# Interleaving the DeltaNet tables by head pairs, forming key norms by rows, and reordering the projection of a hybrid decoder layer

## What was changed

- `project_a`: `w_in[2]` is issued by SP right behind the first conditioning columns, ahead of the mask; `split(2)` moves from ahead of x's scaling to its fifth block; the 8 warm-up products go. The keys' squares are taken after blocks 5 and 6, two pairs each, and PE sums them with an 8-column selector as the stationary side and 512 tokens as the moving side, so that the norms lie in 8 rows; ACT takes the root of the rows before it evacuates block 8, and PE turns them with 8 transposes at the end. `columns` stand after blocks 3 and 6 and at the end.
- `prepare`: six plain blocks, eight value blocks, two plain blocks (value blocks begin at tick 96). Tables interleave two head pairs (or the two scalings of the keys) element by element. `blocks` is cut into single transposes, one after each of tiles 4 to 7 and four behind them; all four pairs' `query` work is done at once, 6 ticks later; the substitution starts 16 ticks after the tiles instead of 6, and the keys come at steps 0, 2, 4 and 6. The decay broadcast is 16 DMAs instead of 4. Near the end SP loads ring chunks 0 and 1 into a buffer of their own.
- `recur`: the same number of `load_t` DMAs, with runs in DRAM of 512 B where they were 256 B (inverse, keys) and 2 KB where they were 512 B (value); 8 loads of `q_bd` and `intra` instead of 12; PE reads inverse, keys, query and intra tables with every second element; no weight load by ACT.

```diff
-PREPARED = [("sbk", 0), ("sbk", 1), ("sbk", 2), ("sbk", 3), *(("sbv", i) for i in range(3)), *(("v", h) for h in range(8)), ("sbv", 3)]
+PREPARED = [("sbk", 0), ("sbk", 1), ("sbk", 2), ("sbk", 3), ("sbv", 0), ("sbv", 1), *(("v", h) for h in range(8)), ("sbv", 2), ("sbv", 3)]
...
+        sp.wait_ge(lo_done, 1)
+        sp.dma_start(raw[:, 0], d["w_in"][2]).then_inc(ld[0], 16)
         sp.wait_ge(sum_done, KD)
         sp.dma_start(mask, d["mask"]).then_inc(ld_mask, 16)
...
-        for n in range(N):
+        for n in range(1, N):
...
-        split(2)
         act.wait_ge(step, 2)
         for k in range(KD + 1):
+            if k == PIECE:
+                split(2)
...
+            if n in (B_Q, B_Q + 1):
+                for b in (2 * (n - B_Q), 2 * (n - B_Q) + 1):
+                    if b >= 2:
+                        act.wait_ge(kss_done, b - 1)
+                    act.activation(sq[:, b % 2], g.x_k[:, b], ACT.Square).then_inc(ksq_done, 1)
+            if n == N - 1:
+                act.wait_ge(kss_done, PAIRS)
+                act.wait_ge(hl_done, KD)
+                act.activation(k_rows, ps_ss[0:HEADS], ACT.Sqrt, bias=g.eps[0:HEADS]).then_inc(kstd_done, 1)
             evacuate(n)
-        act.wait_ge(kss_done, PAIRS)
-        act.activation(g.k_std[:], ps_ss[:, 0:TILES * HEADS], ACT.Sqrt, bias=g.eps[:]).then_inc(kstd_done, 1)
+        act.wait_ge(k_turned, 1)
+        act.activation(g.k_std[:], ps_ss[:, 0:TILES * HEADS], ACT.Copy)
...
-        warm_up(WARMING[0])
         columns(SCALE)
-        warm_up(WARMING[1])
+        warm_up(WARMING)
...
+            if n in (B_Q, B_Q + 1):
+                for b in (2 * (n - B_Q), 2 * (n - B_Q) + 1):
+                    pe.wait_ge(ksq_done, b + 1)
...
+                    for c0 in range(0, S, HALF):
+                        mm = pe.matmul(ps_ss[0:HEADS, c0:c0 + HALF], by_head[:, HEADS - 2 - 2 * b:2 * HEADS - 2 - 2 * b],
+                                       sq[:, b % 2, c0:c0 + HALF], start=b == 0, stop=b == PAIRS - 1)
+                    mm.then_inc(kss_done, 1)
+        columns(4)
+        pe.wait_ge(ld_const, 32)
+        pe.wait_ge(kstd_done, 1)
+        for t in range(TILES):
+            mm = pe.transpose(ps_ss[:, t * HEADS:(t + 1) * HEADS], k_rows[:, t * P:(t + 1) * P],
+                              g.const[0:HEADS, C_IDENT:C_IDENT + HEADS])
...
-KEYS_AT, KEYS_COST = {2: 0, 7: 1, 12: 2, 17: 3}, 2500
-QUERY_AT, CROSS_AT = {21: 1, 23: 2, 25: 3, 27: 4}, 24
+KEYS_AT, KEYS_COST = {0: 0, 2: 1, 4: 2, 6: 3}, 2500
+CROSS_AT, QUERY_TICKS = 24, 6
...
-        if t % (TILES // 2) == TILES // 2 - 1:
-            side("blocks", t // (TILES // 2))
-    side("query", 0)
-    dense(SOLVE_WAIT)
+        if t >= TILES // 2:
+            side("blocks", 0, t - TILES // 2)
+    side("query_decay")
+    for i in range(QUADS):
+        side("blocks", 1, i)
+    side("by_column")
+    dense(QUERY_TICKS)
+    side("query")
+    dense(SOLVE_WAIT - QUERY_TICKS)
+    side("ship_query")
...
-SOLVE_WAIT = 6
+SOLVE_WAIT = 16
...
+                    if n == FULL - 3:
+                        for c in range(FIRST_W):
+                            sp.dma_start(g.first_w[:, c], d["w_tail"][c][:, 0:KD * P]).then_inc(g.first_ld[c], 16)
...
+                        for x in range(4):
+                            to = decay[rows, 2 * x:2 * x + 2, t:t + TILES // 2].rearrange("p h t i -> p h (t i)")
+                            src = by_head[x // 2, x % 2].rearrange("d t i -> d (t i)")
+                            sp.dma_start(to, src.partition_broadcast(CHUNK)).then_inc(ld_g[t // (TILES // 2)], 16)
...
-                dve.tensor_tensor(tile.rearrange(by_head, r=2), prod((ps_a, ps_b)[t % 2]), tile.rearrange(by_head, r=2), ALU.mult)\
-                   .then_inc(tile_done, 1)
+                dve.tensor_tensor(by_parity(0), prod((ps_a, ps_b)[t % 2], 0), by_parity(0), ALU.mult)
+                dve.tensor_tensor(by_parity(1), prod((ps_a, ps_b)[t % 2], 1), by_parity(1), ALU.mult).then_inc(tile_done, 1)
...
-    inv, value = (ph.sb(n, [P, T_SLOTS, PAIRS, P]) for n in ("inv", "value"))
-    keys = ph.sb("keys", [P, T_SLOTS, PAIRS, 2, P])
+    inv, value = ph.sb("inv", [P, T_SLOTS, 2, 2, CHUNK, 2]), ph.sb("value", [P, T_SLOTS, PAIRS, P])
+    keys = ph.sb("keys", [P, T_SLOTS, PAIRS, 2, DK, 2])
...
-                sp.dma_start(inv[half, s, :, half], solved[2 * c + t // 4, t % 4, r]).then_inc(ld_t[s], 16)
-                src = d["keys"][halves[c], t].rearrange("j b (w r k) -> r j (b w) k", w=2, r=2)[r]
-                sp.dma_start(keys[:].rearrange("p s b w k -> p s (b w) k")[half, s, :, half], src).then_inc(ld_t[s], 16)
-                src = d["value"][halves[c], t].rearrange("j (b r v) -> r j b v", b=PAIRS, r=2)[r]
-                sp.dma_start(value[half, s], src).then_inc(ld_t[s], 16)
+                to = inv[half, s, :, r].rearrange("p c i d -> p c (i d)")
+                sp.dma_start(to, d["solved"][2 * c + t // 4, :, t % 4, r::2]).then_inc(ld_t[s], 16)
+                to = keys[half, s, :, r].rearrange("p b k w -> p b (k w)")
+                sp.dma_start(to, d["keys"][halves[c], 2 * t + r]).then_inc(ld_t[s], 16)
+                sp.dma_start(value[half, s], d["value"][halves[c], t, r * PAIRS * DV:(r + 1) * PAIRS * DV]).then_inc(ld_t[s], 16)
...
-        for c in range(FIRST_W):
-            load_chunk(act, g, d, c)
...
-                    mm = pe.matmul(ps_m[:, b * P:(b + 1) * P], k_beta[:, s, b], inv[:, s, b], start=True, stop=True)
+                    mm = pe.matmul(ps_m[:, b * P:(b + 1) * P], key_of[:, s, 0, b], inv_of[b][:, s], start=True, stop=True)
```

212 lines of the change are left out of this document (114 added, 98 removed).

## What the kernel has to compute

```python
h = modulate(rmsnorm(x, norm1_w[l]), shift1, scale1)
proj = h @ w_in[l]
...
dn_qkv = jax.nn.silu(causal_dwconv(dn_qkv, dn_conv_w[l]))
beta = jax.nn.sigmoid(dn_b)
g = -jnp.exp(dn_A_log[l]) * jax.nn.softplus(dn_a + dn_dt_bias[l])
...
q = _l2norm(q.astype(f32)) * (dk ** -0.5)
k = _l2norm(k.astype(f32))
decay = jnp.where(incl, jnp.exp(jnp.where(incl, diff, 0.0)), 0.0)
L = jnp.where(strict, jnp.einsum("bhnid,bhnjd->bhnij", kb, kc) * decay, 0.0)
T = lax.linalg.triangular_solve(eye + L, ..., lower=True, unit_diagonal=True)
u = T @ (vc * bc);  w = T @ (kb * exp(gcum))
intra = jnp.where(incl, jnp.einsum("bhnid,bhnjd->bhnij", qc, kc) * decay, 0.0)
def step(state, inp):
    v_new = u_i - w_i @ state
    o = (q_i * exp(g_i)) @ state + a_i @ v_new
    state = state * exp(g_last) + k_dec.T @ v_new
```

## Baseline

| what | value |
|---|---|
| median of 3 runs | 836.98 us (834.7 to 839.19) |
| the profiled execution's own time | 843.04 us |
| its span on the slowest core (core 1) | 841.7 us; the 8 cores 822.4 to 841.7 |
| PE matmul busy | 735.7 us, 87% |
| DVE, ACT, POOL busy | 398.4, 251.8, 60.5 us |
| DMA | 139.56 MB, mean 166 GB/s |

### Profiler output for the unedited kernel

One profiled execution on the slowest core, in us unless ns is written; L12 is line 12 of the kernel. 1 busy time (PEld: TensorE's weight loads), 2 busy tenths in 40 slices (PEclk: granted clock), 3 DMA queues, 4 the chain that ended last, 5 costly groups with the idle time before them and its releaser, 6 DMA issues. The chain is left out here.

```text
span 841.7 us, 11910 instructions; the slowest of 8 cores (822.4 to 841.7 us)
## 1 busy us (share of the span) xinstructions
PE 735.7 (87%) x4754; PEld 638.1 (76%) x4754; DVE 398.4 (47%) x656; ACT 251.8 (30%) x496; POOL 60.5 (7%) x58
## 2 busy tenths in 40 slices
PE   2993998989797799999976799869799998999995
PEld 1792887977576579888856799869246898999994
DVE  1474788432589975254521222213366424754201
ACT  3305433341921212444430012107234202333200
POOL 0001022410000300000012000000133100000000
PEclk9756999679988976899997989979959998999998
DMA  8994177116214510632229999988630296998600
GB/s 218 313 309 149 46 242 234 55 42 149 92 64 150 178 60 25 150 86 66 74 81 230 268 195 200 167 195 330 247 153 1 66 352 248 314 367 275 214 1 26
DMA packets 86710, 139.56 MB, mean 166 GB/s; under 512 B 34560, under 2 KB 59648, under 8 KB 85632
## 3 DMA queue, kind: packets, MB, share of 16 engines
q1 hardware_dynamic: 86368, 137.76, 55.5%
q10 hardware_dynamic: 288, 1.05, 0.4%
HBM read 121.98 MB, written 16.81 MB: 165 GB/s over the span
## 5 line engine op out<-in xcount | busy, mean ns | idle before, releaser
L1060 PE MATMUL prep_ps_s<-h_hi,h_w_hi 128*128 128x512 f32 x256 | 111.0, 434 | 5.0 <-DVE h_w_lo L954 5.0
L1060 PE MATMUL prep_ps_s<-h_lo,h_w_hi 128*128 128x512 f32 x256 | 106.3, 415 | 0.0
L1060 PE MATMUL prep_ps_s<-h_hi,h_w_lo 128*128 128x512 f32 x256 | 105.8, 413 | 0.0
L1915 PE MATMUL tail_ps_b<-tail_h,weights_ring 128*128 128x130 f32 x704 | 83.3, 281 | 2.6 <-DVE tail_h L1869 2.5
L1915 PEld LDWEIGHTS tail_ps_b<-tail_h,weights_ring 128*128 128x128 f32 x704 | 82.0, 195 | 3.9 <-issue 2.5
L1433 PE MATMUL recur_ps_own<-h_own,weights_ring 128*128 128x130 f32 x448 | 61.7, 291 | 8.3 <-DMA weights_ring<-w_tail_dram 8.2
L1060 PEld LDWEIGHTS prep_ps_s<-h_hi,h_w_hi 128*128 128x128 f32 x256 | 51.6, 202 | 18.8 <-DVE h_w_lo L954 5.4
L1433 PEld LDWEIGHTS recur_ps_own<-h_own,weights_ring 128*128 128x128 f32 x448 | 58.1, 206 | 9.0 <-DMA weights_ring<-w_tail_dram 8.7
L904 DVE SCALAR_TENSOR_TENSOR prep_stage<-prep_ps_s,prep_taps,prep_stage 128x511 f32<-128x511 f32 (+2 forms) x48 | 35.9, 749 | 57.9 <-ACT prep_stage L767 29.5
L1060 PEld LDWEIGHTS prep_ps_s<-h_hi,h_w_lo 128*128 128x128 f32 x256 | 51.3, 200 | 12.9
L1060 PEld LDWEIGHTS prep_ps_s<-h_lo,h_w_hi 128*128 128x128 f32 x256 | 51.8, 202 | 10.7
(11 more groups left out here) (259 smaller groups left out, 1224.6 us busy)
## 6 DMA issues: line engine op xcount, KB each, us to landing
weights_ring<-w_tail_dram SPq DMA_DIRECT2D x106, 512.0 KB, 8.8
h_raw<-w_in_dram SPq DMA_DIRECT2D x25, 514.0 KB, 5.0
pa_wa<-w_ada_dram SPq DMA_DIRECT2D x6, 2048.0 KB, 10.4
early_spare<-w_ada_dram SPq DMA_DIRECT2D x8, 512.0 KB, 22.0
pa_wa<-w_ada_dram SPq DMA_DIRECT2D x8, 512.0 KB, 20.8
proj_dram<-prep_stage SPq DMA_DIRECT2D x16, 256.0 KB, 4.0
keys_dram<-prep_ring SPq DMA_DIRECT2D x4, 1024.0 KB, 5.2
value_dram<-prep_ring SPq DMA_DIRECT2D x8, 512.0 KB, 3.9
```

What stands on the lines that cost most here:

```text
L1060: mm = pe.matmul(ps[half][:], w, h, start=q == 0 and i == 0, stop=q == KD - 1 and i == 2)
L1915: mm = pe.matmul(out_of(i, rhs.shape[-1]), g.ring[:, c % RING_T, j * P:(j + 1) * P], rhs[:, n], start=n == 0, stop=n == total - 1)
```

## A guess before measuring

PE was the engine to follow, slowed by waits and half clock, with DMA binding `recur`; -12 - 2 - 16 - 22 = -52 from 843.0 gave 791, as median 785; likeliest 772 to 796, 8 in 10 within 768 to 818.

## Timing with the edit

New time over old: 0.9635, so faster.

The changed kernel takes 806.46 us (median of 4 runs, 803.93 to 810.38) against 837.74 for the kernel before in the same session: ratio 0.9635, interval [0.9587, 0.9684]. That is 31 us faster. I had said 785, so 21 us less of a gain than forecast: outside the 772 to 796 of the likeliest case, inside the range of 768 to 818. The profiled execution took 803.93 of its own (span 802.6, core 3), where the sum of my terms gave 791.

The account below looks back on a forecast made before the run.

Parts of the forecast that it names:

- Front, -12: Start of `project_a`: earlier weight load and less half clock let PE start sooner, -12 us (bounds -8 and -14).
- Keys' norms, -2: In `project_a`: norms in rows cancel out, root and table load leave the stage's end, -2 us (bounds +3, -6).
- `prepare`, -16: In `prepare`: three long stalls and their half-clock stretches go, smaller new waits come, -16 us (bounds -24, -5).
- SP's 16 broadcasts: In `prepare`: 12 more broadcast DMAs hold SP 9 us at most, partly hidden, delaying a store and weight load; 2 us allowed.
- The third key transposition: In `prepare`: a new stall, waiting for the first keys on DVE right behind the low half, 1.7 us.
- First value block: In `prepare`: a new PE stall at the first value block, 1.5 us.
- Beside the value blocks: In `prepare`: substitution beside value blocks loads DVE 5.8 of 6.03 us a unit, with a backlog; 3 us allowed.
- rival 2: In `prepare`: DVE binds beside value blocks, or SP's 16 broadcasts push ACT so tiles come late; -4, whole 797; chance 0.13.
- `recur`, -22: In `recur`: earlier start, tables at 200 GB/s in place of 129, most table waits and half clock go; -22 us (bounds -29, -2).
- The signs I had named: Expected in the new trace: first product, `prepare` waits and end, `recur` pitch, DMA waits under 5 us, `w` matmul 0.28 to 0.30.
- Rival 5: In `recur`: PE's interleaved reads cost more; 833 at twice the pitch (chance 0.02), 882 at three times; slower chance 0.03.
- rival 4: In `recur`: tables are free of cost at 346 GB/s, no wait but the first, whole 780; chance 0.07.

Follow-up runs that it names:

- first experiment: The kernel before with only the load of `w_in[2]` issued ahead of the mask and `split(2)` moved to the fifth block of x; ratio 0.9848.

## Review

### Why the prediction came out as it did

**Front, -12: right in kind, too small.** Measured -13.6 at the first product. Two steps were taken too low: I counted scale columns and warm-up as equal, but with the columns first ACT scales x at 60.51, not 62.65; and I gave half of the 2.4 us of half clock, where the warm-up of 5.47 us reaches up to the first product, so that it starts at full clock. The load alone is worth 10.8 us of it (first experiment).

**Keys' norms, -2: 0.** Each step was near (10.2 us of products: 9.8; PE idle 4.5: 4.3), the small transposes 0.6 in place of 2. The end of the stage gave 0.8 where I said 2. The -4.0 between the first products of `project_a` and `prepare` is thus not the norms', and most of it is the core: as a median over eight cores this stretch fell by 1 us (the kernel before has 94.6 to 99.4 on its cores, the changed one 94.5 to 95.7). In it the full-clock start gives 2.3 us, 12 products in 2.9 us where they took 5.2, and PE's idle time, 8.7 us in the median where it was 6.5, takes that back.

**`prepare`, -16: the step that failed.** The long stalls went as said. The new ones were sized at 10.3 us and are 17.6 (the cores' list of the changed kernel: 3.41 + 2.53 + 2.34 + 1.37 + 0.92 + 3.76 + 1.17 + 2.14), and against the kernel of the first experiment, which has the old `prepare`, the whole stage gave 0 to 3 us:

- SP's 16 broadcasts: allowance 2, measured 3.4 + 2.5. I had priced 12 more issues at 9 us of the queue, rightly, and then believed most of it hidden; the two stores behind them were the ones for which ACT waits. Sending half of them later takes this away.
- Tile 7: 0.9, measured 2.34.
- The third key transposition: 1.7, measured 1.37. The low half, 1.2: no wait.
- First value block: 1.5, measured 3.8 here, 1.3 to 3.9 by core. I put it to DVE. ACT comes later still, behind the blocks' stores in the queue with the keys' stores; with those out of the way DVE's own 1.5 to 2.2 are left, as sized.
- Beside the value blocks: allowance 3 for DVE, measured 0.9 (for ACT) + 1.2 + 2.1. Halving the substitution shortens the last two by 0.4 and 0.8 us and `prepare` by nothing that shows: DVE's load is close, as the 5.8 of 6.03 us had it, but does not set the stage's length.

And the clock: I let 21.5 us of half clock go with the stalls, 10.7 us. In the trace the three stretches are 23.8 us long (6.8, 6.8, 10.2), and they went; behind the new stalls stand 6.8 and 3.4 us. But as much of the half clock of `prepare` stood elsewhere, among the merges, and stays. Windows of both kernels, the half-clock stretches there, two before and two after:

```profile
313.20:326.90 13.70, 13.70 (x53) 12.44 (x53) 10.38 (x11) 4.27 (x6) 0.00 (x0) 0.50 0.14 40
333.70:343.90 10.20, 10.20 (x41) 9.33 (x41) 0.00 (x0) 2.58 (x6) 0.00 (x0) 0.50 0.20 42
328.20:345.30 17.10, 17.10 (x72) 16.03 (x72) 10.94 (x13) 2.35 (x4) 0.00 (x0) 0.50 0.16 41
352.10:362.30 10.20, 10.20 (x44) 9.51 (x44) 0.00 (x0) 2.69 (x6) 0.00 (x0) 0.50 0.01 2
```

PE does not idle in any of the four, though the third begins 1 us behind the stall of 2.14. They cost 12.0 us before and 13.7 after, of 26 and 20 in the whole stage. The forecast left them out. So on this core the stretches behind stalls gave (23.8 - 10.2) / 2 = 6.8 us of the 10.7, and the merges took 1.7 back. `prepare` gave what rival 2 said (-4) or less, by the second of its two causes; of this term a third came at most. The whole fell into the wide range because that range left room for two rivals together, not because this term was right.

**`recur`, -22: the kind right, the rates and the start wrong.** I had split the 185 GB/s of the earlier trace rows by giving the weights the 346 GB/s of the tail, which left 129 for the tables, and had them rise to 200. The trace keeps size and time of every DMA packet, and these say otherwise. Over 100 us from the first `w` on the slowest core, as a rate on all 16 engines: tables 153 GB/s before (packets of 256 B 164, value packets of 512 B 137) and 183 after (512 B 187, 2 KB 178); weights of 4 KB packets 288 and 292, since they run slower beside the tables than the 364 that they reach in the tail. So a chunk's DMA work fell from 655/153 + 655/288 = 6.6 us to 655/183 + 655/292 = 5.8, where I had 7.0 and 5.2. And PE's pitch without waits alternates between 5.5 and 6.4 us after (5.51 and 6.41 from 475.20 on), 5.96 on the mean; the 6.26 of the earlier trace rows was the longer of two before; the next chunk took 5.5 (499.24 to 505.71 less a wait of 0.95). So DMA bound before, as I had it, but now it is nearly level with PE and not 1 us under it: from 485 on PE does not wait, at a DMA share of 1.01, not below 1.0.

The step that failed is the 1.25 weight blocks for each table: that is the steady state, but at the start SP sends two with each and then five in a row, so the fifth table waits 6.2 us. It is the one wait that kept the term from being met (4 us of waits said, 7.6 measured), with a half-clock stretch around its end: 6.8 us from 457.9 on. The way to the first `w` fell by 0.6 us where I said 2: PE still waits 6.78 us there, since SP's clearing of semaphores and six issues at 0.63 us come ahead of the table's last part.

**The signs I had named.** Two came: no wait for `recur_value` in most chunks (4 of 16), and a `w` matmul of 0.30 us. The others missed: PE's first product at 65.57 us, not 67 to 69; waits for DVE up to 3.76 us in `prepare`, and its end at 412.9 us, 23 and not 30 earlier; DMA waits of 14.4 us in sum in `recur`.

The interleaved reads, which I priced at 0, cost a little. Timeline of PE in the changed kernel, a group of 8 with steps of 8 bytes, and one of 8 without:

```profile
466.06 1.11 PE L1506 MATMUL recur_ps_v<-recur_value,recur_inv 128*128 128x128 f32 x8
467.00 1.06 PE L1483 MATMUL recur_ps_own<-h_own,weights_ring 128*128 128x130 f32 x8
467.90 1.05 PE L1514 MATMUL recur_ps_v<-recur_state,recur_w_neg 128*128 128x128 f32 x8
```

From start to start 0.94 us against 0.90, and the groups are 1.11 us long where those of the kernel before are 1.06: 0.04 to 0.05 us a group, some 2.5 us for 54 groups. Rival 5 needed twice the pitch. The Trainium skill (SBUF — State Buffer, "Door 1: The DMA port swizzle") would have them free; the trace shows 5%, which is near to that. The Trainium skill (DMA: Bandwidth & Descriptors, "Specifications") gives 512 B as the least transfer for line rate; with 187 GB/s for packets of 512 B and 178 for 2 KB, beside 292 for 4 KB in the same 100 us, the measurement says otherwise, and rival 4 falls with it.

**The sum.** -52 said, -39.1 between the own times: 11 missed in `prepare`, 6 in `recur`, against 4 more in the first two stretches and 1 in the last.

### What to carry to other kernels

When a change multiplies the DMAs of one queue, write down what stands behind them in that queue and who waits for it: 16 small issues were 11 us in which two stores could not leave, and four 1 MB stores did the same again 60 us later. A prefetch in the queue ahead of data that is needed sooner is a delay of that data; count its bytes at the start of a stage, not in its steady state. When a stall goes, the next lateness on the same chain shows itself at once. The engine that the profile names may only pass a lateness on: look whether it was idle itself just before. And where two engines are late for the same product by nearly the same time, relieving either alone shows next to nothing. Last, trace the stage that an edit does not touch: here the medians of two traces of one and the same `prepare` lie 6 us apart, more than the change gave in it.

### What the chip showed that I had not expected

- SP's issues of tables and broadcasts take 0.6 to 0.7 us each while its queue is free, and a block's store, 0.32 us by itself, up to 5.08 us behind a 1 MB store; 58 semaphore clears are 3.3 us before a stage's first load.
- Eight products of 128x128 that read with steps of 8 bytes take 0.94 us, 0.90 without.
- In `recur`, packets of 2 KB moved no more bytes a second than packets of 512 B (178 and 187 GB/s as a rate on all 16 engines), and 4 KB packets of weights 292 beside them, 364 in the tail. Yet value packets of 512 B cost more for a byte than the 256 B packets beside them before (137 against 164).
- Of the half clock of `prepare`, 52 us before and 41 after, 23.9 and 27.3 stand among the merges' small products, where PE does not idle.
